# Short convolution per pair of tiles: convolve behind each pair's own product, and gate and split each pair for the output projection

## The edit

VectorE multiplies a unit of the second group into its pair of `cu` tiles and convolves that pair at once, before it turns to the next unit. In the third group it multiplies a pair, waits for ScalarE's rounding of that pair, and subtracts that pair. The split parts are two new buffers, `y_hi` and `y_lo`, in the place of `cu` and `cy`, and the output projection's first unit waits for each pair as it reaches its k tiles. `rows_as`, rows used after the projection, moves from over `cu` to another place.

```diff
@@ -161,8 +161,9 @@
             with ExitStack() as sc:
                 cu = sb("cu", [P, KT, T], F32, sc)
                 cy = sb("cy", [P, KT, T], F32, sc)
-            with ExitStack() as rows:
-                rows_as = sb("rows_as", [P, 4, D], F32, rows)
+            with ExitStack() as sc_split:
+                y_hi = sb("y_hi", [P, KT, T], F32R, sc_split)
+                y_lo = sb("y_lo", [P, KT, T], F32R, sc_split)
             with ExitStack() as rt:
                 sb("rt_gap", [P, 2 * KT * T], F32, rt)
                 rows_g = sb("rows_g", [P, 2, D], F32, rt)
@@ -190,6 +191,9 @@
                 i_cmp = sb("i_cmp", [P, NI, E - 1], F32, rt)
                 item_e = sb("item_e", [P, NI], F32, rt)
         weights.close()
+        with ExitStack() as rows:
+            sb("rows_gap", [P, 9 * M_UNIT], F32, rows)
+            rows_as = sb("rows_as", [P, 4, D], F32, rows)
         with ExitStack() as r1:
             sb("r1_gap", [P, 2048], F32, r1)
             pp = sb("pp", [P, 2, TT, CH], F32, r1)
@@ -690,7 +694,10 @@
                 for m in range(nm):
                     for k in range(kts):
                         if m == 0 and after is not None:
-                            pe.wait_ge(sem("h_lo"), KT * after + (k + 1))
+                            if after == "cy":
+                                pe.wait_ge(sem("cy_split"), k // 2 + 1)
+                            else:
+                                pe.wait_ge(sem("h_lo"), KT * after + (k + 1))
                         for n, (w, v) in enumerate(((wh, mov_hi), (wh, mov_lo), (wl, mov_hi))):
                             for a in range(2):
                                 mm = pe.matmul(psum[:, 4 * s + 2 * m + a, 0:HALF], w[:, k, m, :],
@@ -1160,8 +1167,7 @@
             norm(2)
             pe.wait_ge(sem("rms"), 3)
             square_units(6, U_SC_IN, a_hi, a_lo, after=2)
-            pe.wait_ge(sem("cy_split"), 2)
-            square_units(2, U_SC_OUT, a_hi, a_lo)
+            square_units(2, U_SC_OUT, y_hi, y_lo, after="cy")
             pe.wait_ge(sem("evacuated"), U_MOE)
             for t in range(TT):
                 if t >= 2:
@@ -1498,8 +1504,9 @@
                     act.wait_ge(sem("multiplied"), u + 1)
                     act.activation(cu[:, bass.ds(i * 4 + 2 * s, 2), :].rearrange("p m (a c) -> p (m a) c", a=2),
                                    psum[:, 4 * s:4 * s + 4, 0:HALF], ACT.Copy).then_inc(sem("evacuated"), 1)
-            act.wait_ge(sem("evacuated"), U_SC_IN + N_SC_IN)
-            act.activation(a_hi[:, :, :], cy[:, :, :], ACT.Copy).then_inc(sem("cy_hi"), 1)
+            for j in range(4):
+                act.wait_ge(sem("evacuated"), U_SC_IN + 9 + j)
+                act.activation(y_hi[:, 2 * j:2 * j + 2, :], cy[:, 2 * j:2 * j + 2, :], ACT.Copy).then_inc(sem("cy_hi"), 1)
             act.wait_ge(sem("rows_out"), 32)
             mod_v = mod_rows_d.rearrange("(m w) q -> w m q", w=2)
             alpha_v = alpha_rows_d.rearrange("(k w) q -> w k q", w=2)
@@ -2051,27 +2058,28 @@
                                    AX.X, ALU.add))
             dve.tensor_tensor(shr[0:1, :, :], shr[0:1, :, :], rtb[0:1, :].unsqueeze(1).broadcast_to([1, 2, E]), ALU.add)                .then_inc(sem("router_w"), 1)
 
-            with dve.Fori(0, 2) as i:
-                for s in range(2):
-                    u = i * 2 + (U_SC_IN + 4 + s)
-                    dve.wait_ge(sem("multiplied"), u + 1)
-                    dve.wait_ge(sem("evacuated"), U_SC_IN + 4)
-                    v = cu[:, bass.ds(i * 4 + 2 * s, 2), :].rearrange("p m (a c) -> p (m a) c", a=2)
-                    dve.tensor_tensor(v, v, psum[:, 4 * s:4 * s + 4, 0:HALF], ALU.mult).then_inc(sem("evacuated"), 1)
-            dve.wait_ge(sem("evacuated"), U_SC_IN + 8)
-            for k in range(KT):
-                conv(cy[:, k, :], cu[:, k, :],
-                     lambda j: col2[:, C_SCCONV + 8 * j + k:C_SCCONV + 8 * j + k + 1], "sconv", 5 * k)
-            dve.wait_ge(sem("sconv"), 5 * KT)
-            with dve.Fori(0, 2) as i:
-                for s in range(2):
-                    u = i * 2 + (U_SC_IN + 8 + s)
-                    dve.wait_ge(sem("multiplied"), u + 1)
-                    v = cy[:, bass.ds(i * 4 + 2 * s, 2), :].rearrange("p m (a c) -> p (m a) c", a=2)
-                    dve.tensor_tensor(v, v, psum[:, 4 * s:4 * s + 4, 0:HALF], ALU.mult).then_inc(sem("evacuated"), 1)
-            dve.wait_ge(sem("cy_hi"), 1)
-            dve.tensor_tensor(a_lo[:, :, :], cy[:, :, :], a_hi[:, :, :].bitcast(F32), ALU.subtract)\
-                .then_inc(sem("cy_split"), 2)
+            def sc_tiles(ap, j):
+                return ap[:, 2 * j:2 * j + 2, :].rearrange("p m (a c) -> p (m a) c", a=2)
+
+            for j in range(4):
+                q = j % 2
+                dve.wait_ge(sem("multiplied"), U_SC_IN + 5 + j)
+                dve.wait_ge(sem("evacuated"), U_SC_IN + 4 + j)
+                dve.tensor_tensor(sc_tiles(cu, j), sc_tiles(cu, j), psum[:, 4 * q:4 * q + 4, 0:HALF], ALU.mult)\
+                    .then_inc(sem("evacuated"), 1)
+                dve.wait_ge(sem("evacuated"), U_SC_IN + 5 + j)
+                for k in (2 * j, 2 * j + 1):
+                    conv(cy[:, k, :], cu[:, k, :],
+                         lambda o: col2[:, C_SCCONV + 8 * o + k:C_SCCONV + 8 * o + k + 1], "sconv", 5 * k)
+            for j in range(4):
+                q = j % 2
+                dve.wait_ge(sem("multiplied"), U_SC_IN + 9 + j)
+                dve.wait_ge(sem("sconv"), 5 * (2 * j + 2))
+                dve.tensor_tensor(sc_tiles(cy, j), sc_tiles(cy, j), psum[:, 4 * q:4 * q + 4, 0:HALF], ALU.mult)\
+                    .then_inc(sem("evacuated"), 1)
+                dve.wait_ge(sem("cy_hi"), j + 1)
+                dve.tensor_tensor(y_lo[:, 2 * j:2 * j + 2, :], cy[:, 2 * j:2 * j + 2, :],
+                                  y_hi[:, 2 * j:2 * j + 2, :].bitcast(F32), ALU.subtract).then_inc(sem("cy_split"), 1)
             out_units(U_SC_OUT, 16)
             for t in range(TT):
                 dve.wait_ge(sem("x_t"), TT + t + 1)
```

## The computation

```python
def shortconv_mixer(x, w_in, conv_w, w_out, grid):
    gate_b, gate_c, u = jnp.split(x @ w_in, 3, axis=-1)
    y = gate_b * local_op(dwconv_centred, gate_c * u, grid, conv_w)
    return y @ w_out
```

## The kernel as it stood

| | |
|---|---|
| time, median of three | 2484.76 us |
| profiled execution, its own time | 2484.36 us |
| span in the profile | 2482.6 us |
| TensorE matmul (PE) busy | 2196.1 us (88%) |
| VectorE (DVE) busy | 1178.4 us (47%) |
| ScalarE (ACT) busy | 910.5 us (37%) |
| GpSimd (POOL) busy | 866.3 us (35%) |
| mean granted TensorE clock | 0.932 |

### Its profile

One profiled execution on the slowest core, in us unless ns is written; L12 is line 12 of the kernel. 1 busy time (PEld: TensorE's weight loads), 2 busy tenths in 40 slices (PEclk: granted clock), 3 DMA queues, 4 the chain that ended last, 5 costly groups with the idle time before them and its releaser, 6 DMA issues.

```text
span 2482.6 us, 45084 instructions
## 1 busy us (share of the span) xinstructions
PE 2196.1 (88%) x17758; PEld 2010.5 (81%) x17758; DVE 1178.4 (47%) x1475; ACT 910.5 (37%) x1180; POOL 866.3 (35%) x389
## 2 busy tenths in 40 slices
PE   5999979888888579999999979778799999999991
PEld 3999957777777568999999879778688888888881
DVE  5000045555555133111112150724688888888885
ACT  3101034444444312100110020001578778777773
POOL 3655223333333335564665435433100100100111
PEclk8999869999999789999999989888799999999996
DMA  6334233333333111221322112232799999999995
GB/s 234 111 119 151 102 119 107 112 112 112 112 112 96 47 51 51 84 82 46 84 68 81 62 48 72 68 93 102 251 388 384 384 389 383 387 385 387 385 384 221
DMA packets 293640, 432.43 MB, mean 174 GB/s; under 512 B 15841, under 2 KB 192090, under 8 KB 293466
## 3 DMA queue, kind: packets, MB, share of 16 engines
q1 hardware_dynamic: 264682, 380.28, 43.6%
q10 hardware_dynamic: 25248, 37.48, 4.4%
q0 software_dynamic: 3600, 13.11, 1.5%
HBM read 406.11 MB, written 28.38 MB: 175 GB/s over the span
## 4 chain that ended last, share of the span: by engine, by line
PE 77%; DVE 10%; issue 6%; ACT 4%; POOL 1%; DMA 1%; SPq 0%; DVEq 0%; POOLq 0%; ACTq 0%
PE psum L696 37%; PE psum L1077 16%; PE psum L1096 8%; PE psum L842 6%; DVE cy L1741 1%; PE psum L716 1%; PE psum L1136 1%; PE psum L817 1%; ACT ojunk L1270 1%; DVE hp L1619 1%; PE psum L1043 1%; DVE qf L1741 1%; DVE a_lo L1626 1%; POOL w_lo L521 1%; DVE rstd L1603 1%
## 5 line engine op out<-in xcount | busy, mean ns | idle before, releaser
L460 DVE TENSOR_TENSOR m_lo<-m_raw,m_hi 128x2048 fp32r<-128x2048 f32 (+2 forms) x240 | 520.9, 2199 | 81.6 <-ACT m_hi L1535 80.3
L1535 ACT ACTIVATE m_hi<-m_raw 128x2048 fp32r<-128x2048 f32 (+1 forms) x254 | 445.6, 1770 | 42.8 <-PE psum L1077 16.7
L696 PE MATMUL psum<-a_hi,w_hi 128*128 128x320 f32 x1728 | 402.3, 314 | 60.4 <-DVE a_lo L1626 28.7
L518 POOL TENSOR_TENSOR w_hi<-raw,zero 128x2048 fp32r<-128x2048 f32 (+2 forms) x68 | 248.7, 3657 | 510.9 <-PE psum L696 397.6
L696 PE MATMUL psum<-a_lo,w_hi 128*128 128x320 f32 x1728 | 398.5, 312 | 0.0
L696 PE MATMUL psum<-a_hi,w_lo 128*128 128x320 f32 x1728 | 397.6, 312 | 0.0
L696 PEld LDWEIGHTS psum<-a_hi,w_hi 128*128 128x128 f32 x1728 | 291.8, 190 | 69.1 <-issue 38.1
L521 POOL TENSOR_TENSOR w_lo<-raw,w_hi 128x2048 fp32r<-128x2048 f32 (+2 forms) x68 | 329.3, 4843 | 5.3
L696 PEld LDWEIGHTS psum<-a_lo,w_hi 128*128 128x128 f32 x1728 | 293.7, 191 | 0.0
L696 PEld LDWEIGHTS psum<-a_hi,w_lo 128*128 128x128 f32 x1728 | 293.2, 190 | 0.0
L460 POOL TENSOR_TENSOR m_lo<-m_raw,m_hi 128x1536 fp32r<-128x1536 f32 x14 | 49.1, 3510 | 568.5 <-ACT m_hi L1535 568.5
(11 more groups left out here) (329 smaller groups left out, 3311.0 us busy)
## 6 DMA issues: line engine op xcount, KB each, us to landing
m_raw<-in_moe_w_dram SPq DMA_DIRECT2D x376, 512.0 KB, 6.7
m_raw<-in_moe_w_dram SPq DMA_DIRECT2D x112, 384.0 KB, 6.0
raw<-in_mod_w_dram SPq DMA_DIRECT2D x40, 1024.0 KB, 5.4
raw<-in_ffn_w_dram SPq DMA_DIRECT2D x44, 512.0 KB, 4.8
raw<-in_dn_w_in_dram SPq DMA_DIRECT2D x32, 512.0 KB, 4.6
raw<-in_sc_w_in_dram SPq DMA_DIRECT2D x24, 512.0 KB, 4.1
projected<-stage ACTq DMA_DIRECT2D x16, 640.0 KB, 3.1
mod_raw<-in_mod_w_dram SPq DMA_DIRECT2D x8, 1024.0 KB, 13.5
```

The costliest lines, as they stand in the source:

```text
L460: eng.tensor_tensor(m_lo[q][:, 0:n], m_raw[s][:, 0:n], m_hi[q][:, 0:n].bitcast(F32), ALU.subtract)\
L518: pool.tensor_tensor(w_hi[s][:, 0:cols], raw[s][:, 0:cols], zero[:, :].broadcast_to([P, cols]), ALU.add)\
L696: mm = pe.matmul(psum[:, 4 * s + 2 * m + a, 0:HALF], w[:, k, m, :], v[:, k, a * HALF:(a + 1) * HALF], start=(k == 0 and n == 0), stop=(k = ...
L1535: act.activation(m_hi[q][:, 0:n], m_raw[s][:, 0:n], ACT.Copy).then_inc(sem("m_high"), 1)
```

## Forecast, written ahead of the run

TensorE was taken to set the stage's time, at 14.1 us per product unit. Stops and restarts, 17.1 + 13.9 + 2 x 2.3 = 35.6 us off, with say 1 us back, gave 2450 us, range 2446 to 2457.

## Timing with the edit

The kernel now needs 1.3% less time.

The changed kernel takes 2450.06 us (median of four runs, 2442.81 to 2455.51) against 2484.61 us for the one before (2477.94 to 2486.49). The ratio is 0.987, 95% interval [0.985, 0.989]: 1.3% faster, well clear of the noise. The profiled execution took 2455.51 us, the longest of the four; its span is 2453.7 us.

A forecast was written before the change was run, and what follows sets the result against it.

The forecast's parts named there:

- The first stop: TensorE's 17.10 us wait before the last group's third product goes, as a pair's 12.7 us fits under a 14.1 us unit.
- the sum: Over TensorE's two stops and two restarts: 17.1 + 13.9 + 2 x 2.3 = 35.6 us off, with 0 to 4.5 us back.
- The second stop: TensorE's 13.94 us wait before the output projection nearly goes: last pair some 5 us, reached 5.3 us into the projection.
- the hold by GpSimd: At the output projection, GpSimd holds up VectorE's work on the last pair by about 1 us.
- The 0 to 4.5 us set aside for GpSimd's second operation: Before the projection, up to 4.5 us of the second stop stay if GpSimd's second operation comes first; say 1.
- The restarts: Behind each of TensorE's two stops matmuls start at a lower clock, costing about 2.3 us each; both go.
- The way to a slower kernel: Convolution and weight split block each other, some 24 us per pair; TensorE waits 40 us, about 2490 us; chance slower 0.03.

## Looking back

### Why the prediction was right

**The main cause.** TensorE sets the time in this stage, and the change took away its two long stops there: 17.1 us in which it waited for a PSUM half while VectorE convolved all eight tiles in one go, and 13.9 us in which it waited for gate, rounding and remainder of the whole tensor before the output projection. With them went two restarts at a low clock, 2.3 us each: two units behind the first stop took 30.5 us where 28.2 is full rate, four behind the second 58.6 where 56.3 is. The stage from its first product to the last projection matmul shrank from 268.4 to 232.9 us, by 35.6 us; 17.1 + 13.9 + 2 x 2.3 = 35.6. The kernel went from 2484.61 to 2450.06 us, and 2450 was predicted. That the median meets the forecast to 0.1 us is luck, as the four runs range from 2442.81 to 2455.51 us; that the stage lost what the sum said is not. One reading in the prediction was wrong without bearing on the sum: it gave a product unit 192 matmuls, where a unit has 96 and the rows of 192 are two units; the 14.1 us per unit are right.

**The first stop** was forecast to vanish because the product into `cu` and the convolutions of a pair take 12.7 us against 14.1 us of a unit. Right: VectorE now does them behind each unit and still idles 1.20 us before the next. With the convolution per pair alone the stage took 248.5 us, 19.9 less than before, and the second stop stayed at 13.95 us; with the convolutions of the changed kernel put back into one go the first stop returned with 16.7 us and the stage took 252.1 us. So the two parts are separate gains that add. That the fit matters was shown by convolving every tile twice: TensorE stopped for 12.1 and 1.6 us, and the kernel took 2464.41 us.

**The second stop** was forecast to nearly vanish, since the last pair needs about 5 us and the projection reaches that pair 5.3 us after it starts. Right, but with nothing to spare: the last remainder ended 5.0 us behind the start of its gate, and the matmuls that need it first took 0.52 us where the others take 0.46, so TensorE came to them just before they were free and lost 0.06 us. That so little of the stop was left is in part luck: the forecast put the hold by GpSimd at about 1 us where it was 0.7 (2.17 - 1.49), an error larger than the margin. When the projection was made to wait for all pairs, it stopped for 5.2 us and then lost 2.7 us at a low clock, and the stage took 240.7 us; pairwise work alone therefore takes 8.8 of the 13.9 us, and the wait by pair the rest. The time of that whole kernel, 2451.26 us, is too near 2450.06 to show it. The 0 to 4.5 us set aside for GpSimd's second operation were not needed: that operation waited for VectorE instead (5.76 us, against 4.64 us alone).

**The restarts** were forecast at 2.3 us each. Right: the kernel after runs 15 units in 211.5 us, 0.3 us over full rate. Behind the two stops of the kernel before the granted clock was 0.60 and 0.57 over some 6 us and 1.00 in the 6 us after; in the kernel after it is 1.00 from 1455 to 1680 us. The share of the clock was not tested by itself, with TensorE kept busy through a stop; it is read from these rows.

**The way to a slower kernel** was that convolution and weight split block each other, so that each pair takes 24 us. With the work as it is a pair meets only one split and takes 12.9 us (14.08 - 1.20), because it is done before the next split starts. When every tile was convolved twice, the first pair met the next split too and took 25.8 us, while a pair beside no split took 12.0 us.

**What stays open.** The new buffers were not tried with a whole-tensor split, so what they give by themselves is not separated from the pairwise order that needs them. Nor was the move of `rows_as` tried by itself; the two stops and two restarts add up to what the stage lost, so nothing there is left for it to explain. The execution that was profiled after the change was 6.6 us longer outside the stage; its granted clock in the layer ahead (330 to 870 us) was 0.90 against 0.92 in the one before, on unchanged code.

### What to carry to other kernels

Where one engine sets the time, look for its stops, and put the work it waits for behind its pieces that are already running; the gain here was the length of the stop plus the restart at a low clock. Check that a piece of the hidden work fits under a piece of the running work, with the holds by other engines counted in, and that a consumer takes its pieces in the order in which they get done. When the spread of the whole time is as large as a part of the gain, measure the stage in the trace.

### What the runs showed of the hardware that was not expected

VectorE and GpSimd took turns where all operands of the VectorE instruction were in SBUF. In the kernel after GpSimd's row pair at the last gate is:

```profile
1623.80 3.60 POOL L522 TENSOR_TENSOR w_hi<-raw,zero 128x2048 fp32r<-128x2048 f32 x1 [4.63 <-PE psum L703]
1627.48 5.76 POOL L525 TENSOR_TENSOR w_lo<-raw,w_hi 128x2048 fp32r<-128x2048 f32 x1
```

The gate, which reads PSUM, keeps its 1.49 us beside `w_hi`. The remainder, with two SBUF operands, takes 2.17 us there and 1.49 us where no split runs (seen in the run with the convolutions put back into one go). It ends at 1628.75, and `w_lo`, which needs 4.64 us alone, takes 5.76. One VectorE instruction thus gets in between two GpSimd instructions. The Trainium skill, "SBUF — State Buffer", section "Who interferes with whom", says that a VectorE instruction with two SBUF inputs contends with a GpSimd instruction that reads SBUF, for ports that it calls an exclusive lock; the trace agrees, with these numbers.

The clock fell at different times behind the same short pause. Both kernels pause TensorE for 2.50 us before the transposes behind the projection. The stretch of 6 us that holds the first of them and the next 6 us, before and then after (window, us, busy times by engine, granted clock, DMA share, GB/s):

```profile
1712.00:1718.00 6.00, 4.56 (x36) 3.85 (x37) 4.76 (x6) 2.65 (x5) 0.00 (x0) 1.00 1.03 386
1718.00:1724.00 6.00, 6.00 (x45) 6.00 (x43) 4.22 (x5) 4.68 (x8) 0.77 (x1) 0.75 1.05 386
```

```profile
1682.00:1688.00 6.00, 5.40 (x32) 5.12 (x32) 3.85 (x5) 2.26 (x4) 0.00 (x0) 0.72 1.03 386
1688.00:1694.00 6.00, 5.58 (x50) 5.58 (x49) 4.29 (x6) 5.08 (x9) 0.01 (x1) 0.97 1.05 385
```

Of the two levels, the kernel before had 2.4 GHz through the transposes and 1.2 GHz later (0.50 from 1722 to 1724 us); the changed kernel had 1.2 GHz at once (0.50 from 1684 to 1686 us) and 2.4 GHz again from 1688 us on. The change does not decide it: the run with the convolution per pair alone had slow transposes too (32 in 5.4 us), and the run where the projection waited for all pairs fast ones (16 in 2.0 us, as in the kernel before). A short stop cost no less than a long one: in the run where the projection waited for all pairs, the stop of 5.2 us was followed by 2.7 us lost, against 2.3 us behind each stop of the kernel before and 1.8 us behind the 13.95 us of the convolution per pair alone. The granted clock behind the 5.2 us was 0.50 in the 6 us from 1617 us on (columns as above):

```profile
1617.00:1623.00 6.00, 5.47 (x21) 5.50 (x22) 0.38 (x1) 0.00 (x0) 4.79 (x1) 0.50 1.04 300
```
